# Pairing attention heads on TensorE and opening two output products with three side-by-side chunks in a two-block layer

**Trace summary.** How to read it: one execution, slowest core, us unless ns; L and a number is a source line. 1 busy time by engine, 2 the same in 40 slices (tenths; PEclk the granted TensorE clock), 3 DMA queues, 4 the chain that set the end, 5 groups by cost and what they waited for, 6 DMA issues and landing times.

```text
span 3399.2 us, 43477 instructions
## 1 busy us (share of the span) xinstructions
PE 3099.1 (91%) x18098; PEld 2416.4 (71%) x18098; DVE 1922.1 (57%) x2855; ACT 1278.3 (38%) x2353; POOL 357.1 (11%) x361
## 2 busy tenths in 40 slices
PE   8999999999999999999989999999997768777776
PEld 8888877999999999998979988444442223332232
DVE  6546565555555555676765444555556555555554
ACT  4435444453544445565444343222222222222221
POOL 1001000100000000100001001222131222121120
PEclk9999999999999999999989999999999989999999
DMA  7435445555555555544445445999999999999997
GB/s 221 147 124 189 140 146 183 186 179 182 184 186 180 182 185 196 196 155 166 161 161 186 139 148 239 431 430 431 430 421 431 430 428 431 431 431 431 431 430 339
DMA packets 94337, 911.06 MB, mean 268 GB/s; under 512 B 10360, under 2 KB 14840, under 8 KB 19132
## 3 DMA queue, kind: packets, MB, share of 16 engines
q0 software_dynamic: 37680, 540.03, 37.2%
q1 hardware_dynamic: 48816, 344.95, 29.0%
q10 hardware_dynamic: 7644, 23.30, 2.2%
HBM read 898.81 MB, written 9.44 MB: 267 GB/s over the span
## 4 chain that ended last, share of the span: by engine, by line
PE 69%; DMA 21%; DVE 5%; ACT 3%; issue 1%; ACTq 0%; POOL 0%; DVEq 0%; POOLq 0%
PE sums L552 15%; PE sums L554 15%; PE sums L553 15%; PE sums L966 10%; DMA area<-in_uv,cst 9%; DMA hT<-in_uv,cst 5%; DMA ringx<-in_uv,cst 3%; DMA ring<-in_uv,cst 3%; PE sums L922 2%; PE sums L576 2%; PE sums L578 2%; PE sums L577 2%; DVE area L2096 1%; ACT cst L1011 1%; PE sums L626 1%
## 5 line engine op out<-in xcount | busy, mean ns | idle before, releaser
L1588 DVE TENSOR_TENSOR wl<-ring,wh 128x1024 fp32r<-128x1024 f32 x612 | 749.7, 1230 | 636.4 <-ACT wh L1011 635.6
L1011 ACT ACTIVATE wh<-ring 128x1024 fp32r<-128x1024 f32 x612 | 643.8, 1054 | 483.4 <-PE sums L554 434.4
L1011 ACT ACTIVATE cst<-cst 128x1 f32<-128x1 f32 (+2 forms) x786 | 234.0, 299 | 902.9 <-DVE cst L2096 840.3
L966 PE MATMUL sums<-area,cst 128*128 128x512 f32 x984 | 457.0, 610 | 99.1 <-ACT cst L1011 99.1
L966 PEld LDWEIGHTS sums<-area,cst 128*128 128x128 f32 x984 | 183.1, 193 | 354.7 <-issue 190.4
L2096 DVE CUSTOM_DVE_ANT_0 area<-area 128x2048 f32<-128x2048 f32 x123 | 281.8, 2291 | 256.2 <-DMA area<-in_uv,cst 256.2
L966 PE MATMUL sums<-ringx,cst 128*128 128x512 f32 x656 | 304.0, 609 | 62.8 <-ACT cst L1011 62.8
L552 PE MATMUL sums<-inputs,wh 128*128 128x256 f32 x1152 | 333.7, 290 | 11.9 <-DVE inputs L1621 7.5
L553 PE MATMUL sums<-inputs,wh 128*128 128x256 f32 x1152 | 327.6, 284 | 0.0
L554 PE MATMUL sums<-inputs,wl 128*128 128x256 f32 x1152 | 327.5, 284 | 0.0
L552 PE MATMUL sums<-normed,wh 128*128 128x256 f32 x1024 | 290.0, 283 | 0.0
(11 more groups left out here) (323 smaller groups left out, 5870.5 us busy)
## 6 DMA issues: line engine op xcount, KB each, us to landing
ring<-in_w_in_a SPq DMA_DIRECT2D x66, 1024.0 KB, 4.9
ring<-in_w_up SPq DMA_DIRECT2D x64, 1024.0 KB, 4.8
ring<-in_w_down SPq DMA_DIRECT2D x64, 1024.0 KB, 4.8
ring<-in_w_out SPq DMA_DIRECT2D x32, 1024.0 KB, 4.8
ring<-in_w_in_b SPq DMA_DIRECT2D x16, 1024.0 KB, 4.8
ring<-in_w_xk SPq DMA_DIRECT2D x16, 1024.0 KB, 5.2
ring<-in_w_xv SPq DMA_DIRECT2D x16, 1024.0 KB, 4.9
ring<-in_w_xq SPq DMA_DIRECT2D x16, 1024.0 KB, 4.9
```

Source lines behind the costliest of these rows:

```text
L966: mm = te.matmul(sums[t][:, 512 * i:512 * i + 512], diag[:, n % 2, :], v[:, 512 * i:512 * i + 512], start=False, stop=n % 128 == 127)
L1011: return sc.activation(out, in_, f, **kw)
L1588: ve.tensor_tensor(wl[:, j % 3, :], ring[:, load % 3, j % 2 * 1024:j % 2 * 1024 + 1024], wh[:, j % 3, :], ALU.subtract).then_inc(lo_in, 1)
```

**Timings so far.**

| | before |
|---|---|
| median of 3 runs | 3400.9 us (3400.03 to 3401.44) |
| profiled execution, its own time | 3400.98 us |
| its span | 3399.2 us |
| TensorE busy | 3099.1 us (91%) |
| VectorE busy | 1922.1 us (57%) |
| ScalarE busy | 1278.3 us (38%) |
| GpSimd busy | 357.1 us (11%) |
| chain that ended last | TensorE 69%, DMA 21%, VectorE 5%, ScalarE 3% |

**Reference program.**

```python
# first block: 8 MLA, 8 forgetting (fox), 8+8 NSA and 8 sliding-window heads, each in the form
s = jnp.einsum('bhqd,bhkd->bhqk', qi, k) * scale      # 96-wide heads for MLA, 64-wide for the others
if fcum is not None:                                  # fox alone
    s = s + args[2][..., :, None] - fcum[:, :, None, :]
s = jnp.where(mask, s, NEG_INF)                       # NSA and sliding window add a bias table first
p = jax.nn.softmax(s, axis=-1)
o = jnp.einsum('bhqk,bhkd->bhqd', p, v)

# second block
ret = head_group_norm(chunkwise_retention(q, k, v), ret_gn_g)          # 8 heads of 128
ret = silu(g) * ret
lru = rg_lru_group(xb, yb, ...)                                        # 1024 wide
h = h + jnp.concatenate([ret, lru], axis=-1) @ w_out
h = h + memory_cross_attention(rms_norm(h), rms_norm(mem), w_xq, w_xk, w_xv, w_xo)   # 4 heads of 512
h = h + peer_ffn(rms_norm(h), ...)                                     # 128 gathered experts a token
```

**Patch.** Three parts, with the same dense products, weights and outputs as before.

1. In the first block TensorE issues the scores of two heads together, alternating between them, in two banks; it issues the values of two heads together too, alternating between columns 0 to 63 and 64 to 127 of the array. The scores wait until the biases of both heads before have been added. ScalarE and VectorE still go head by head; a third PT buffer is added.
2. Of w_out2 and w_xo the first three chunks of output columns are computed side by side in three banks, first the first halves of all three, then the second halves. They are now the last dense steps of the weave. The second halves hold the input that comes last: for w_out2 the rows are reordered so that the LRU part comes first and the retention part second. Inputs are split as heads finish, the high part into `uh`, and the loads of keys move behind w_out2.
3. Between retention steps lie 1.9 dense steps instead of 2.2 (1.4 in the last head), and in the last cross-attention head 2.0 instead of 4.0.

```diff
             def attention(heads, u0, roots):
                 n = len(heads)
                 def scores(x):
-                    hd, u = heads[x], u0 + x
-                    bank = banks[3 + u % 2]
-                    on.wait_ge(biased, u - 1)
+                    u = u0 + x
+                    on.wait_ge(biased, u)
                     for qt, a, b in BLOCKS:
-                        f = "f" in hd
-                        mm = te.matmul(bank[:, a:b], hd["q"][:, qt * P:(qt + 1) * P], hd["k"][:, 0:b - a], start=True,
-                                       stop=not f)
...
+                        for e in range(2):
+                            hd, bank = heads[x + e], banks[3 + e]
+                            f = "f" in hd
+                            mm = te.matmul(bank[:, a:b], hd["q"][:, qt * P:(qt + 1) * P], hd["k"][:, 0:b - a],
+                                           start=True, stop=not f)
...
                 def values(x):
-                    hd, u = heads[x], u0 + x
-                    half_, p = u % 2, u // 2
-                    bank = banks[6 + p % 2]
-                    r = 64 * half_
-                    on.wait_ge(out_off, p - 1)
-                    on.wait_ge(pt_in, u + 1)
-                    te.matmul(bank[r:r + 64, 0:256], hd["v0"][:, 0, hd["v"]:hd["v"] + 64], PT[u % 2][:, 0:256],
-                              start=True, stop=False)
-                    te.matmul(bank[r:r + 64, 128:256], hd["v0"][:, 1, hd["v"]:hd["v"] + 64], PT[u % 2][:, 256:384],
-                              start=False, stop=True).then_inc(valued, 1)
+                    u = u0 + x
+                    bank = banks[6 + u // 2 % 2]
+                    on.wait_ge(out_off, u // 2 - 1)
+                    on.wait_ge(pt_in, u + 2)
+                    for part, y, z in ((0, slice(0, 256), slice(0, 256)), (1, slice(128, 256), slice(256, 384))):
+                        for e in range(2):
+                            hd, r = heads[x + e], slice(64 * e, 64 * e + 64)
+                            mm = te.matmul(bank[r, y], hd["v0"][:, part, hd["v"]:hd["v"] + 64], PT[(u + e) % 3][:, z],
+                                           start=part == 0, stop=part == 1)
+                            if part:
+                                mm.then_inc(valued, 1)
                 scores(0)
                 for x in range(n + 2):
-                    if x + 1 < n:
-                        scores(x + 1)
-                    if 0 <= x - 2 < n:
-                        values(x - 2)
+                    if x % 2 and x >= 3:
+                        values(x - 3)
                     yield
                     if 0 <= x - 1 < n:
                         turn(x - 1)
+                    if x % 2 and x + 1 < n:
+                        scores(x + 1)
                     yield
...
+            def three(hi, lo, where, gate, last):
+                b = [bank_of() for c in range(3)]
+                for part in range(2):
+                    for c in range(3):
+                        j = half.n
+                        half.one()
+                        on.wait_ge(lo_in, j + 1)
+                        for k8 in range(8):
+                            k = 8 * part + k8
+                            if c == 0:
+                                split_ready(where, k)
+                            x = slice(k8 * P, (k8 + 1) * P)
+                            te.matmul(b[c][:, 0:T], wh[:, j % 3, x], hi[:, k, :], start=k == 0, stop=False)
+                            te.matmul(b[c][:, 0:T], wh[:, j % 3, x], lo[:, k, :], start=False, stop=False)
+                            mm = te.matmul(b[c][:, 0:T], wl[:, j % 3, x], hi[:, k, :], start=False, stop=k == 15)
+                            if k8 == 7:
+                                mm.then_inc(half_spent, 1)
+                            if k8 == 3:
+                                yield
+                            if part and c == 0 and k8 == last:
+                                yield gate
+                        yield
...
             def projections2():
...
+                yield from three(uh, x1h, "w_out2", "?r7", 6)
             def recurrences():
...
-                yield 2.2
+                for j in range(3):
+                    yield
+                yield 1.9
                 yield "?v1"
                 for h in range(8):
                     yield f"?h{h}"
+                    if h == 7:
+                        yield 1.4
...
+                yield "+r7"
             def queries():
                 for h in range(4):
-                    yield from chunks3(4, x1h, ql, split_ready, "w_xq", f"x{h}", None if h else "xattn")
+                    yield from chunks3(4, ih, ql, split_ready, "w_xq", f"x{h}", None if h else "xattn")
+                yield from three(uh, il, "w_xo", "?m3", 3)
             def memory():
                 for h in range(4):
                     yield f"?x{h}"
+                    if h == 3:
+                        yield 2.0
...
+                yield "+m3"
...
             weave(recurrences(), projections2(), 3.9)
-            for _ in chunks3(16, ih, il, split_ready, "w_out2"):
+            for _ in chunks3(13, uh, x1h, split_ready, "w_out2"):
                 pass
             weave(memory(), queries(), 4.0)
-            for _ in chunks3(16, il, ih, split_ready, "w_xo"):
+            for _ in chunks3(13, uh, il, split_ready, "w_xo"):
                 pass
...
+    def three(a):
+        h = a[0:3].reshape(3, 128, 2, 1024).transpose(2, 0, 1, 3).reshape(3, 2, 128, 1024).transpose(0, 2, 1, 3)
+        return _np.concatenate([h.reshape(3, 128, 2048), a[3:]])
...
-    arrays["w_out2"] = chunks(I["w_out_2"][0])
+    arrays["w_out2"] = three(chunks(_np.concatenate([I["w_out_2"][0][1024:], I["w_out_2"][0][:1024]])))
-    arrays["w_xo"] = chunks(I["w_xo_2"][0])
+    arrays["w_xo"] = three(chunks(I["w_xo_2"][0]))
```

More of the change, by code:

```diff
@@ L264, in program @@
         S = [ar(384) for _ in range(3)]
-        PT = [ar(384) for _ in range(2)]
+        PT = [ar(384) for _ in range(3)]
         cb = ar(2, 8 * 15)
@@ L305, in program @@
         ql = pair("queries", 12288)[0]
-        ox = pair("attended", 16896, F32)[0]
+        ox = pair("attended", 16896, F32)[1]
         second = ExitStack()
@@ L309, in program @@
         ar = Area(area2, 0, 16896)
-        yb, oh2 = xn[:, 8:16, :], xn[:, 0:8, :]
+        yb, oh2 = xn[:, 0:8, :], xn[:, 8:16, :]
         xb, q2 = ar(8, T), ar(8, T)
@@ L620, in scores @@
                 def scores(x):
-                    hd, u = heads[x], u0 + x
-                    bank = banks[3 + u % 2]
-                    on.wait_ge(biased, u - 1)
+                    u = u0 + x
+                    on.wait_ge(biased, u)
                     for qt, a, b in BLOCKS:
-                        f = "f" in hd
-                        mm = te.matmul(bank[:, a:b], hd["q"][:, qt * P:(qt + 1) * P], hd["k"][:, 0:b - a], start=True,
-                                       stop=not f)
[L628 to L633, removed]
+                        for e in range(2):
[3 more added lines that the diff above has]
+                                           start=True, stop=not f)
+                            if f:
+                                te.matmul(bank[:, a:b], fcum[:, qt * P:(qt + 1) * P],
+                                          C("ident", 1, hd["f"], 8).to_broadcast([8, b - a]), start=False, stop=False)
+                                mm = te.matmul(bank[:, a:b], C("sel8", 128, 128 * hd["f"], 8), nfcum[:, 0:b - a],
+                                               start=False, stop=True)
+                            if qt == 1:
+                                mm.then_inc(scored, 1)
                 def turn(x):
@@ L1091, in chunks3, with three @@
                     yield "+" + part if part and n == ns[-1] else None
+            def three(evict, gate):
+                for part in range(2):
+                    for c in range(3):
+                        next_half()
+                        yield
+                        if part and c == 0:
+                            yield gate
+                        if part:
+                            on.wait_ge(half_spent, half.n)
+                            evict(c)
+                        yield
             def spill_out(dst, width):
@@ L1149, in attention @@
                         u = u0 + x - 1
-                        on.wait_ge(valued, u - 1)
+                        on.wait_ge(valued, u - 2)
                         on.wait_ge(turned, u + 1)
-                        act(PT[u % 2], banks[5][:, 0:384], ACT.Copy).then_inc(pt_in, 1)
+                        act(PT[u % 3], banks[5][:, 0:384], ACT.Copy).then_inc(pt_in, 1)
                     if x < n:
@@ L1311, in projections2 @@
                     yield from chunks3(range(3), None, f"h{h}")
+                yield from three(behind("w_out2", "xattn", ih, lambda n: G("xattn", n), xh_in), "?r7")
             def decay_rates():
@@ L1350, in recurrences @@
                 yield
```

(62 more changed lines are left out.)

**After the run.** The edit saved 0.95% of the run time.

The changed kernel took 3368.5 us (median of 4 runs, 3367.3 to 3371.9) beside 3401.2 us of the kernel before (3400.0 to 3403.7, 4 runs): a ratio of 0.9905, interval 0.9887 to 0.9922, or 32.7 us less. The span of its profiled execution is 3367.2 us against 3399.2 us.

A forecast was written before the change was run, and what follows sets the result against it. TensorE was taken to bound the kernel up to the expert steps; 22 us (attention), 17 us (retention's end) and 9 us (cross-attention's end) summed to 48 us, giving 3353 us, range 3336 to 3374 us.

The forecast's parts named there:

- The expert steps: Stage behind the TensorE-bound part: expected to keep its length, while TensorE time saved earlier moves everything behind it forward.
- Pairs of 64-wide heads: Late attention: heads in different array halves run at once; 12 late pairs save 0.75 us each on scores, about 0.7 on values.
- MLA and fox heads: First-block attention: values save about 0.7 us a pair; fox scores half of 0.75 us a pair, MLA scores nothing.
- End of retention: 23.6 us gap in dense work: some 20 us of it put before the gate, 16 to 18 us saved.
- End of cross-attention: Gap of 17.0 us needing about 7 us at full clock; less 1 us for banks, 9 us saved.
- The way to a slower end: Scores of 20 pairs, tied to both earlier heads' biases, hold TensorE 3.3 us each, 66 us in all: 3419 us; slower 0.05.

**Why the prediction held in direction and range, and promised too much.**

The forecast was 3353 us, in a range of 3336 to 3374 us, from three savings: 22 us in attention, 17 us at the end of retention and 9 us at the end of cross-attention. The kernel took 3368.5 us instead of 3401.2 us. It was faster as forecast and the time lies in the upper part of the range, but 32.7 us were saved where 48 us had been summed. Against the sum, the end of retention gave some 8.5 us too little, the MLA and fox heads 8 us and the end of cross-attention 2 us; the late attention gave nearly 3 us more.

**Main cause of the gain.** About half comes from pairing heads: put into the kernel before by itself, it took the time from 3400.5 to 3383.0 us. The other half comes from the ends of retention (278.0 us for that stage before, 269.5 us after) and of cross-attention (225.2 and 218.3 us), where dense work now stands in what had been idle time. That the three side-by-side chunks do this, and what the new spacing adds, was read from the traces and not run apart. The expert steps kept their length, within 0.1 us, as forecast.

**Pairs of 64-wide heads: right.** The step said that two heads working in different halves of the array run at once and save some 1.45 us a late pair. Two heads' scores now take 0.86 us where one took 0.85, and two heads' values 0.81 us where one took 0.79; that is 1.6 us a pair, 19 us for 12 late pairs, of which 17.8 us are left by the start of the MLP. Overlap, and not fewer changes between dense and attention work, is shown by scores that stood alone between dense matmuls before the change: two 64-wide heads in different row halves took 0.87 us there and one 0.84, two 96-wide heads 1.12 us and one 0.47. The Trainium skill says in "TensorEngine Tiling (Array Packing)", section "Key Properties", that different tiles can load weights and multiply in parallel; these traces agree, with 0.86 us for the scores of two heads beside 0.85 for one. Alternating between the heads, which I had taken to be a condition, is none: with head after head the pair took the same 0.81 and 0.86 us and the kernel 3370.8 us.

**MLA and fox heads: the step that failed in attention.** The forecast had about 7 us for them (values of 8 pairs, half a saving on the fox scores), and the last row product of that stretch came 1.0 us later instead (from 0.3 us earlier to 4.2 us later in the five kernels with the same fox pairs). The values did overlap (0.80 us for two heads), but three things took it back. The scores of fox pairs saved nothing: two heads in one run take 5.66 us, where one took 2.73, with 8-row products between those of the two halves. TensorE waited 2.1 us, in four waits, for VectorE ahead of transposes. And the granted clock fell, which was not in the sum at all: from 175 to 250 us it was 0.91 of full before and 0.84 after, that is 13.5 us and 24 us at 1.2 GHz, 6.8 us and 12 us lost. TensorE waits for nothing there; what it does is one run of scores for a head or, now, for two, with eight 8-row records for each head. With these 8-row products padded to 128 rows by zeros, and TensorE's instructions otherwise the same, the clock stayed full and the kernel took 3356.9 us, 11.7 us less. The fall could be seen beforehand: in the trace of before the clock from 180 to 190 us was 0.83 of full.

**End of retention: right mechanism, wrong size.** The gate is the point where the three side-by-side chunks must wait for the last retention head. The forecast put some 20 us of dense work ahead of it and expected 16 to 18 us back; 8.5 us came. The dense work was the mis-sized term. Ahead of the gate lie three halves of 24 matmuls and 21 of the next, 93 matmuls; at 0.1195 us each that is 11.1 us. They would make 20 us only at about 0.21 us each, which is what they take at half clock. The waits were put too small too: 2.5 us for three banks (1 us forecast) and 4.8 us at the gate (3 us), and behind them the clock fell to 0.52 and 0.50 of full for 3.5 and 6.1 us. With a bank asked for only when its chunk begins, the bank wait and its stretch of low clock vanished and the stage took 263.7 us; some 1.7 us of that come from a shorter stretch at half clock behind the gate, for which no cause is shown. With the last head's steps spaced 0.9 dense steps apart instead of 1.4 the gate's wait was 2.0 us, a new wait of 1.0 us with a stretch of half clock came ahead of it, and the stage took 266.6 us. How the two would add up was not measured.

**End of cross-attention: nearly right.** 6.9 us came instead of 9. Waits of 3.7 us remain in the three chunks (two of 1.5 us for split inputs, 0.7 us for a bank) where 1 us was forecast; the clock stays full, where it had been 0.80 in the gap before.

**The way to a slower end did not occur.** The forecast's strongest way to a slower kernel was that scores tied to the biases of both heads before would hold TensorE 3.3 us a pair; no wait of a scores product shows in the trace of after.

**What to carry to other kernels.**

Small matmuls of different heads that use different row or column halves of the array should stand together in the instruction stream, in either order; with 8-row products between them, as in the fox scores here, nothing overlapped. When work is moved into a gap, count its instructions and multiply by their pitch at full clock, since rows beside a gap may show the half clock; then look for what the moved work itself must have first, such as a free bank. Look at the granted clock of a stretch also where the engine never waits: here padding 8-row products to 128 rows with zeros gave back 11.7 us.

**What the runs showed of the hardware.**

- The clock fell with narrow float32 products and without any idle time: with 8-row products in the fox scores the granted clock was 0.66 of full from 180 to 190 us, with the same products on 128 rows 1.00. Whether it is the rows used or something else that goes with them was not separated.
- In executions of five kernels with the same paired fox instructions the mean clock from 175 to 250 us was 0.80 to 0.86, and the last row product of the fox stretch started at 285.1 to 289.6 us; differences of a few us between these kernels are therefore read by stage.
- In the changed kernel a wait of 2.5 us and one of 4.8 us were each followed by a stretch at half clock, of 3.5 and 6.1 us; one of 0.8 us was not. The length of a wait does not settle it by itself: with the last head's steps closer together, a wait of 1.0 us, shortly behind one of 0.8 us, was followed by 3.1 us at half clock and one of 2.0 us by none, and with a bank asked for per chunk the same wait of 4.8 us was followed by 2.7 us.
